# Gathers of a mixture-of-experts stage read the raw stream in float32, and one more weight panel moves out of the ring

### What does this kernel compute?

```python
x = x + g1 * y
h = rms_norm(x, norm2_g[l]) * (1.0 + sc2) + sh2
x = x + g2 * grouped_moe(h, router_w, router_b, moe_w_gu[l], moe_w_down[l])
...
gu = jnp.einsum('td,edf->etf', t, w_gu)
g, u = split_cols(gu, (EXPERT_FF, EXPERT_FF))
act = jax.nn.silu(g) * u * gate_dense.T[:, :, None].astype(t.dtype)
y = jnp.einsum('etf,efd->td', act, w_down)
```

### What was edited?

All gathers read `x_raw` in float32, and every slot map carries the root. The parts `x_hi` and `x_lo`, and the ScalarE and VectorE instructions that make them, go away. `x_raw` gets its own memory; the residual is added back from `x_raw` and not from `xs`. The memory of `xs` and a buffer `x_spare` form a third front buffer, which takes the X panel of the first expert of block 3 (`NATURAL`); that panel leaves the ring's list. It is loaded once the order is known and `xs` has been read.

```diff
         for b in range(NATURAL, BLOCKS + 1):
             if b < BLOCKS and b != SECOND:
-                out += [("X", k) for k in BLOCK[b]]
+                out += [("X", k) for k in BLOCK[b] if k != NATURAL]
...
-FRONT_OF = {0: 0, 1: 1, 3: 1}
+FRONT_OF = {(0, 1): 0, (1, 1): 1, (3, 0): 2, (3, 1): 1}
...
-        x_hi = sb("x_hi", [P, T, D], F32R)
-        x_lo = sb("x_lo", [P, T, D], F32R)
-        slots = sb("slots", [P, 2, T, 4 * SLOTS], F32R)
+        x_spare = sb("x_spare", [P, T, D])
+        x_raw = sb("x_raw", [P, T, D])
+        slots = sb("slots", [P, 2, T, 4 * SLOTS])
...
         front = [[view(o, KC * P) for o in (1024, 4096, 5120, 6144)],
-                 [xh[:, 0, :], xh[:, 1, :], gb[:, 0, :], view(3072, KC * P)]]
+                 [xh[:, 0, :], xh[:, 1, :], gb[:, 0, :], view(3072, KC * P)],
+                 [x_spare[:, 0, :], x_spare[:, 1, :], xs[:, 0, :], xs[:, 1, :]]]
...
-                    if (kind, k) == ("X", NATURAL):
+                    if (kind, k) == ("X", NATURAL + 1):
                         ...
                         load_front(l, 1, 1)
+                        sp.wait_ge(order_ready, l + 1)
+                        e[NATURAL] = sp.value_load(order[0:1, NATURAL:NATURAL + 1], min_val=0, max_val=POS - 1)
+                        sp.wait_ge(x_turned, 4 * (l + 1))
+                        sp.wait_ge(raw_dve, 3 * (l + 1))
+                        sp.wait_ge(raw_act, l + 1)
+                        load_front(l, 2, e[NATURAL], 0)
...
                     for t in range(T):
-                        for x_part in (x_hi, x_lo):
-                            ins = pe.matmul(b[:, c * w:(c + 1) * w], x_part[:, t, cc * P:(cc + 1) * P],
-                                            slots[:, t, 0:w], start=(t == 0 and x_part is x_hi),
-                                            stop=(t == T - 1 and x_part is x_lo))
+                        ins = pe.matmul(b[:, c * w:(c + 1) * w], x_raw[:, t, cc * P:(cc + 1) * P], slots[:, t, 0:w],
                                         start=(t == 0), stop=(t == T - 1))
...
                 def residual_in(k):
-                    pe.matmul(bank[4 + k][:, :], ident[:, :], xs[:, k // 2, (k % 2) * W:(k % 2) * W + W],
-                              start=False, stop=False, skip_group_check=True)
+                    turned = x_raw[:, k // 2, (k % 2) * W:(k % 2) * W + W].rearrange("p (c q) -> p q c", c=4)
+                    pe.matmul(bank[4 + k][:, :], ident[:, :], turned, start=False, stop=False, skip_group_check=True)
...
-                for h in range(2):
-                    for t in range(T):
-                        high_part(t, h)
...
-                low_part(l, 0)
...
-                            ins = dve.tensor_scalar(dst[:, t, o:o + r], slot_no[:, 0:r], table[:, t, c:c + 1], None,
-                                                    ALU.is_equal)
+                            ins = dve.tensor_scalar(dst[:, t, o:o + r], slot_no[:, 0:r], table[:, t, c:c + 1],
+                                                    rstd[:, t:t + 1], ALU.is_equal, ALU.mult)
...
-                low_part(l, 1)
```

More of the change, by code:

```diff
@@ L200 @@
 MERGED_AT = 3
-FRONT_OF = {0: 0, 1: 1, 3: 1}
+FRONT_OF = {(0, 1): 0, (1, 1): 1, (3, 0): 2, (3, 1): 1}
+FRONT_BLOCKS = (0, 1, 3)
 def body_place(l, item):
@@ L403, in trunk @@
         hT_all = hT[:, :, :].rearrange("p c n -> p (c n)")
-        x_hi = sb("x_hi", [P, T, D], F32R)
-        with nc.sbuf_tensor("x_raw", [P, T, D], F32) as x_raw:
-            pass
-        x_lo = sb("x_lo", [P, T, D], F32R)
-        with nc.sbuf_tensor("slots_first", [P, T, 4 * SLOTS], F32) as slots_first:
-            pass
-        slots = sb("slots", [P, 2, T, 4 * SLOTS], F32R)
+        x_spare = sb("x_spare", [P, T, D])
+        x_raw = sb("x_raw", [P, T, D])
+        slots = sb("slots", [P, 2, T, 4 * SLOTS])
         pcur = [slots[:, k] for k in range(2)]
@@ L445, in trunk @@
         front_done, half_in = sem("front_done"), sem("half_in")
-        front_in = [sem("front_in0"), sem("front_in1")]
+        front_in = [sem("front_in0"), sem("front_in1"), sem("front_in2")]
         panel_in = [sem(f"panel_in{s}") for s in range(PANELS)]
@@ L491, in trunk @@
         xs_back, stats_in, fg_half = sem("xs_back"), sem("stats_in"), sem("fg_half")
-        hi_ready, lo_ready = sem("hi_ready"), sem("lo_ready")
         pg_built, order_ready, slots_ready, first_done = (sem(n) for n in (
@@ L580, in load_pre, with load_front @@
                         sp.dma_start(rb_row[:, :], router_b.partition_broadcast(P)).then_inc(rb_in, 16)
-            def load_front(l, n, expert):
-                src = gu_v[l][1, expert]
+            def load_front(l, n, expert, half=1):
+                src = gu_v[l][half, expert]
                 for c in range(4):
@@ L612, in load_body @@
                     if k not in e:
-                        if k == NATURAL:
-                            sp.wait_ge(order_ready, l + 1)
                         e[k] = sp.value_load(order[0:1, k:k + 1], min_val=0, max_val=POS - 1)
@@ L1298, in gather @@
                     for t in range(T):
-                        for x_part in (x_hi, x_lo):
-                            ins = pe.matmul(b[:, c * w:(c + 1) * w], x_part[:, t, cc * P:(cc + 1) * P],
-                                            slots[:, t, 0:w], start=(t == 0 and x_part is x_hi),
-                                            stop=(t == T - 1 and x_part is x_lo))
[L1303 to L1308, removed]
-                    for t in range(T):
-                        ins = pe.matmul(b[:, c * w:(c + 1) * w], x_raw[:, t, cc * P:(cc + 1) * P], slots_first[:, t, 0:w],
+                        ins = pe.matmul(b[:, c * w:(c + 1) * w], x_raw[:, t, cc * P:(cc + 1) * P], slots[:, t, 0:w],
                                         start=(t == 0), stop=(t == T - 1))
@@ L1378, in rows @@
                     b = (fill_y if k == 2 else fill_t)("H", g, n)
[L1379 to L1383, removed]
                     gather(b, chunks(g, n), pcur[g % 2], width(g)).then_inc(h_full if k == 2 else t_full, 1)
@@ L1396, in up @@
                     g = group_of(b)
-                    in_front = b in FRONT_OF and half == 1
+                    in_front = (b, half) in FRONT_OF
                     places = [body_place(l, ("XY"[half], k)) for k in BLOCK[b][1 if in_front else 0:]]
@@ L1401, in up @@
                     if in_front:
-                        pe.wait_ge(front_in[FRONT_OF[b]], {0: 64 * (l + 1), 1: 128 * l + 64, 3: 128 * l + 128}[b])
+                        n = FRONT_OF[b, half]
+                        pe.wait_ge(front_in[n], 128 * l + (64 if b == 1 else 128) if n == 1 else 64 * (l + 1))
                     if half == 0 and b >= 2:
@@ L1408, in up @@
                     done = gate_up(bank[b % 2], hg_of[g][:, 4 * half:4 * half + 4, o:o + SLOTS],
-                                   ([lambda c: front[FRONT_OF[b]][c]] if in_front else [])
+                                   ([lambda c: front[FRONT_OF[b, half]][c]] if in_front else [])
                                    + [chunk_of(pl.slot) for pl in places], half == 0, half == 1)
@@ L1415, in up @@
                         done[0].then_inc(first_done, 1)
-                    if in_front:
+                    if in_front and half == 1:
                         done[0].then_inc(front_done, 1)
@@ L1582, in tail_squares @@
                     square(2 * l + 2, k).then_inc(*((ssq_ready, 1) if k == 3 else (tail_free, 1)))
-            def high_part(t, h):
-                act.activation(chunks4(x_hi[:, t, h * W:(h + 1) * W]), fours(xs[:, t, h * W:(h + 1) * W]), ACT.Copy,
-                               scale=rstd[:, t:t + 1]).then_inc(hi_ready, 1)
             def rows_0(ph):
@@ L1779, in route @@
                 act.activation(chunks4(x_raw[:, 1, W:2 * W]), fours(xs[:, 1, W:2 * W]), ACT.Copy).then_inc(raw_act, 1)
-                act.wait_ge(pow_done, NORM_ROOT[2 * l + 1])
-                for h in range(2):
-                    for t in range(T):
-                        high_part(t, h)
                 act.wait_ge(modp_out, l + 1)
@@ L1817, in experts @@
                     else:
-                        if b in FRONT_OF:
-                            act.wait_ge(front_done, 3 * l + list(FRONT_OF).index(b) + 1)
-                        for k in BLOCK[b][1 if b in FRONT_OF else 0:]:
+                        if b in FRONT_BLOCKS:
+                            act.wait_ge(front_done, 3 * l + FRONT_BLOCKS.index(b) + 1)
+                        for k in BLOCK[b][1 if b in FRONT_BLOCKS else 0:]:
                             pl = body_place(l, ("Y", k))
@@ L2014, in raw_rows @@
                    .then_inc(raw_dve, 1)
[L2016 to L2022, removed]
             def norm(ph):
@@ L2431, in route @@
                     for t in range(T):
-                        ins = dve.tensor_scalar(slots_first[:, t, b * SLOTS:(b + 1) * SLOTS], slot_no[:, 0:SLOTS],
```

(8 more changed lines are left out.)

### What did one profiled run look like?

One profiled execution on the slowest core, in us unless ns is written; L12 is line 12 of the kernel. 1 busy time (PEld: TensorE's weight loads), 2 busy tenths in 40 slices (PEclk: granted clock), 3 DMA queues, 4 the chain that ended last, 5 costly groups with the idle time before them and its releaser, 6 DMA issues.

```text
span 823.1 us, 12119 instructions
## 1 busy us (share of the span) xinstructions
PE 760.4 (92%) x4946; PEld 399.5 (49%) x4946; DVE 371.3 (45%) x899; ACT 172.4 (21%) x422; POOL 14.9 (2%) x62
## 2 busy tenths in 40 slices
PE   4999999999999998867999999999999999998764
PEld 2567465464333333222867888855653434332221
DVE  1177988573322221202779956364563331221202
ACT  2033241341111110001300244252431111110101
POOL 2000000000000000000000000000000000000000
PEclk9999999999999999989999999999899999999978
DMA  9999999599999999999999925355878999999993
GB/s 345 389 387 386 386 387 411 234 415 432 421 425 420 425 422 430 424 425 400 386 387 364 323 104 205 129 206 194 345 274 330 427 418 401 428 425 430 423 423 158
DMA packets 67643, 295.12 MB, mean 359 GB/s; under 512 B 3200, under 2 KB 4864, under 8 KB 51968
## 3 DMA queue, kind: packets, MB, share of 16 engines
q1 hardware_dynamic: 65600, 291.16, 89.1%
q10 hardware_dynamic: 1840, 2.62, 0.9%
q0 software_dynamic: 144, 0.52, 0.2%
HBM read 292.18 MB, written 1.05 MB: 356 GB/s over the span
## 4 chain that ended last, share of the span: by engine, by line
PE 62%; issue 21%; DMA 13%; DVE 3%; ACT 1%; SPq 0%; POOL 0%; DVEq 0%; POOLq 0%; ACTq 0%
PE bank L934 17%; PE bank L1323 12%; DMA ring<-w_gu_dram 10%; PE bank L930 5%; PE bank L1345 5%; PE bank L1128 3%; DMA ring<-ev_w_in_dram 2%; PE bank L1300 2%; PE bank L1061 2%; PE bank L1077 2%; PE bank L835 2%; PE bank L1360 1%; PE bank L750 1%; PE bank L810 1%; PE bank L1310 1%
## 5 line engine op out<-in xcount | busy, mean ns | idle before, releaser
L1323 PE MATMUL bank<-ring,scr 128*64 128x512 f32 (+1 forms) x992 | 197.5, 634 | 31.7 <-DMA ring<-w_gu_dram 19.7
L934 PE MATMUL bank<-hT,ring 128*128 128x256 f32 x640 | 141.6, 380 | 0.4 <-DVE hT L1985 0.4
L1323 PEld LDWEIGHTS bank<-ring,scr 128*64 128x64 f32 (+1 forms) x992 | 57.3, 133 | 155.1 <-issue 129.3
L934 PEld LDWEIGHTS bank<-hT,ring 128*128 128x128 f32 x640 | 120.5, 190 | 17.6 <-issue 1.3
L1345 PE MATMUL bank<-ring,scr 128*64 128x512 f32 (+1 forms) x544 | 102.4, 597 | 0.4 <-issue 0.4
L1893 DVE SCALAR_TENSOR_TENSOR gb<-ring,small,gb 128x512 f32<-128x512 f32 x91 | 68.4, 752 | 3.2
L2524 DVE SCALAR_TENSOR_TENSOR hT<-bank,small,gb 128x512 f32<-128x512 f32 x26 | 19.5, 750 | 90.2 <-PE bank L1345 88.6
L930 PE MATMUL bank<-ring,hT 128*128 128x512 f32 x128 | 57.0, 598 | 1.1 <-DMA ring<-ev_w_in_dram 0.6
L1345 PEld LDWEIGHTS bank<-ring,scr 128*64 128x64 f32 (+1 forms) x544 | 29.3, 127 | 54.9 <-issue 52.7
L2511 DVE TENSOR_TENSOR hT<-bank,hT 128x256 f32<-128x256 f32 x28 | 11.9, 424 | 80.8 <-ACT hT L1823 80.8
L2289 DVE SCALAR_TENSOR_TENSOR tail<-scr,col,tail 128x256 f32<-128x256 f32 x120 | 47.7, 474 | 0.0
(11 more groups left out here) (340 smaller groups left out, 798.2 us busy)
## 6 DMA issues: line engine op xcount, KB each, us to landing
ring<-w_gu_dram SPq DMA_DIRECT2D x58, 2048.0 KB, 20.3
ring<-w_down_dram SPq DMA_DIRECT2D x28, 2048.0 KB, 17.4
ring<-ada_w_dram SPq DMA_DIRECT2D x24, 2048.0 KB, 15.8
ring<-od_w_in_dram SPq DMA_DIRECT2D x9, 2048.0 KB, 19.6
ring<-ev_w_in_dram SPq DMA_DIRECT2D x5, 2048.0 KB, 19.8
ring<-w_down_dram SPq DMA_DIRECT2D x8, 1024.0 KB, 27.4
scr<-w_gu_dram SPq DMA_DIRECT2D x12, 512.0 KB, 11.9
ring<-ev_w_out_dram SPq DMA_DIRECT2D x2, 2048.0 KB, 18.6
```

Of the source, the lines that this page charges most:

```text
L934: ins = pe.matmul(banks[h][:, m * 256:(m + 1) * 256], w[:, c, (2 * h + m) * P:(2 * h + m + 1) * P], x_part[:, c, :], start=(c == 0 and m = ...
L1323: ins = pe.matmul(b[o:o + r, :].rearrange("p (u f) -> p u f", u=2), h[:, c, r * i:r * i + r], wm, start=(first and c == 0), stop=(last and ...
```

### How long did it take before?

| what | before |
|---|---|
| median of 3 runs | 822.95 us (822.6 to 826.71) |
| the profiled execution, its own time | 824.78 us |
| its span | 823.1 us |
| TensorE busy | 760.4 us (92%) |
| VectorE, ScalarE busy | 371.3 us, 172.4 us |
| weight queue | 291.16 MB, 89.1% of 16 engines |
| mean DMA rate | 359 GB/s |

### What did the forecast say?

The prediction took the weight stream to bound the kernel, so the end moves only if the DMA moves. Its sum was 823 - 4.9 + 6 + 1.5 = 825.5 us, likeliest, with a range of 818 to 831.

### Faster or slower?

Run time went up by 1.7%.

The changed kernel is slower: 838.26 us (837.07 to 838.58, five runs) against 822.95 us, a ratio of 1.017 (95% interval 1.015 to 1.019). The profiled execution took 838.26 us, its span is 836.5 us.

A forecast was written before the change was run, and what follows sets the result against it.

The forecast's parts named there:

- The bound: From 700 to 760 us, and alike in layer 0: the weight stream bounds, DMA at 426 GB/s, TensorE idling 4 of 60.
- The gathers' price: Blocks 0 to 6: float32 gathers make TensorE late by 1.4 + 1.4 and 0.65 per later block, about 6 us.
- the queue's reserve: At block 4's down panel release: landing 12.0 us less 4.9, at most 7 us; layer 0 loses 0 to 3 us.
- The third panel's gain: Layer 1 after the route: 2.1 MB fetched before the first panel is freed, 4.9 us; nothing in layer 0.
- The second part: Layer 1: the DMA, 4.9 us ahead, empties sooner and waits, losing perhaps 1 to 2 us beyond the gain.
- ScalarE and VectorE: The removed high and low parts on these engines stand beside the chain: 0.

### Why was the prediction wrong?

The main cause of the 15.3 us: the float32 gathers make TensorE late in the first blocks of each layer, the ring panels are freed that much later, and the weight stream, which bounds the rest of the layer, stands still. With the float32 gathers kept, the third panel back in the ring and the residual read as before, the kernel took 836.3 us against 823.1 for the kernel before in the same runs, which is 13.2 us of the loss; with the third panel kept, and the gathers of all but the first two blocks as rounded pairs again, 824.3 us.

**Which way the time would go.** The forecast was 825.5 us (its terms, 823 - 4.9 + 6 + 1.5, add up to 825.6), with the gain of the third panel and the cost of the gathers nearly cancelling, in a range of 818 to 831. The time was 838.3 us, outside it.

**The bound.** That the stream bounds the late blocks, and that TensorE's work counts only where it holds the stream up, was right. 7.2 us of TensorE work, added to each layer of the kernel before, cost 12.7 us over both layers in blocks 0 and 1 and nothing in blocks 9 and 10 (835.8 and 823.2 us, against 823.1).

**The gathers' price.** About 6 us of lateness was forecast at the moment when the down panel of block 4, which block 5 uses too, comes free; the second down panel of block 6 takes its place in the ring. That panel was issued 7.7 us later. The chain of waits gives the terms: 1.5 us in each of blocks 0 and 1, 0.77 in each of blocks 2 to 6, and 0.86 for the first matmul that adds the residual back, which had not been priced at all, though its operand is now read in another order. The forecast was low by 1.7 us, and this is not the main error. The Trainium skill, "FP8 and Floating Point Precision", section "TensorE Precision Notes", says that true float32 takes four passes through the array. The trace agrees in size, though it shows two instructions for such a matmul and not four: a 256-column float32 gather matmul takes 3.65 / 8 = 0.46 us here, a rounded one 2.10 / 16 = 0.13.

**The step that failed: the queue's reserve.** The reserve is how much later a panel could be issued before the DMA runs out of work. The prediction read a landing time of 12.0 us for the panels that wait for this release, took off 4.9 us of streaming, and put the reserve at "at most 7 us", with "0 to 3 us lost" in layer 0. Layer 0 lost 6.7 us: its end moved from 387.8 to 394.5 us. Two mistakes lie in it. The 12.0 was the median of two issues in layer 1, 14.0 and 9.9 us, and the one that matters is the 9.9; layer 0 had 8.8. And a panel that finds an empty queue still needs far more than 4.9 us, as the changed kernel shows. The DMA issues, for this one panel in layer 0 and in layer 1 (count, KB, us to landing), in the kernel before:

```profile
ring<-w_down_dram SPq DMA_DIRECT2D x1, 2048.0 KB, 8.8
...
ring<-w_down_dram SPq DMA_DIRECT2D x1, 2048.0 KB, 9.9
```

and in the changed kernel, where the stream had stopped before the issue:

```profile
264.00:266.00 2.00, 2.00 (x12) 0.72 (x10) 0.00 (x0) 0.32 (x1) 0.00 (x0) 1.00 0.41 172
266.00:268.00 2.00, 2.00 (x16) 0.42 (x16) 0.75 (x1) 0.32 (x1) 0.00 (x0) 1.00 0.00 0
268.00:270.00 2.00, 2.00 (x24) 0.52 (x16) 0.00 (x0) 0.31 (x1) 0.00 (x0) 1.00 0.80 217
```

```profile
ring<-w_down_dram SPq DMA_DIRECT2D x1, 2048.0 KB, 7.8
...
ring<-w_down_dram SPq DMA_DIRECT2D x1, 2048.0 KB, 7.6
```

An empty queue lands it in 7.8 and 7.6 us, so the reserve before was 8.8 - 7.8 = 1.0 us in layer 0 and 9.9 - 7.6 = 2.3 us in layer 1, and 7.7 us of lateness went through almost whole: 7.7 - 1.0 = 6.7 us, what layer 0 lost. These reserves are good to 1 or 1.5 us, no better. With the float32 gathers, but the third panel back in the ring, the panel was issued 6.8 us later in layer 0 and the layer ended 6.9 us later, where the same sum leaves 5.8. The Trainium skill, "DMA: Bandwidth & Descriptors", section "Anatomy of one DMA — SWDGE (gpsimd) path", fits a transfer as 2.0 us plus its bytes at 436 GB/s; by it 2.1 MB would take an estimated 6.8 us. That fit is for another issuing path, but the trace agrees that the bytes at the streaming rate are not all: 7.6 and 7.8 us against 4.9.

**The third panel's gain.** Its 4.9 us were to come in layer 1 and to be eaten there by the same wait, with 1 to 2 us more lost. The first part happened: with the third panel kept and the gathers as cheap as before, the stream was ahead after the route and then stood still, at 247 GB/s from 660 to 670 us and 215 from 685 to 690, and the kernel took 824.3 us. So the early start was worth nothing while the later panels were freed at the old times. The second part was sized too small, mostly for the same reason as in layer 0: layer 1 lost another 6.7 us. The early start is not needed for that. With the float32 gathers and the third panel back in the ring, layer 1 from its first gather to the end still became 6.2 us longer, where 7.0 us of lateness, added up from the same prices with the residual's old read, less the reserve of 2.3 would leave 4.7. Why more than that came through in layer 1 is open.

**ScalarE and VectorE.** The work taken from them was forecast as worth nothing. VectorE became 4.7 us less busy and ScalarE 9.0, and no part of that shows in the time of the run that kept these savings, 824.3 us.

Not shown by itself: the residual's slower read. Its 0.86 us for a pair of passes is read from the chain, and the run with the third panel back in the ring had the old read too, so that its 1.9 us against the changed kernel hold the residual and the third panel together.

### What carries over to other kernels?

Where a ring of buffers feeds a stream-bound stage, look for the moment at which the queue is nearly empty, and price TensorE work by whether it stands ahead of the release that the queue then waits for. Read the reserve from the landing time of that very transfer, less the landing time on an empty queue, not less bytes over rate, and allow for an error of an us or two. Here one more buffer ahead of such a release moved the wait and did not remove it.

### What did the runs show of the hardware?

The residual's matmul reads its moving operand over 512 columns with a step of 512 bytes from one element to the next, four at a time, and took 1.92 us for its two passes, at a granted clock of 1.00. Before, and in the run with the third panel back in the ring, the columns lay one after another, and the two passes took 1.06 and 1.05 us. The Trainium skill, "SBUF — State Buffer", section "Door 1: The DMA port swizzle", says that an access which crosses to a new 16-byte line pays a penalty; the trace agrees in direction.

A 2.1 MB panel, issued by SyncE when the DMA had run empty, landed 7.6 to 7.8 us after its issue (three such issues, the third 7.7 us, with rounded gathers and the third panel kept). A full stream carried 425 GB/s in this kernel, by which the panel's bytes alone are 4.9 us.
